# The rotary add of an attention stage on VectorE instead of GpSimd

### What is the reference?

```python
def rope(x, positions):
    half = HEAD_DIM // 2
    ...
    x1, x2 = xf[..., :half], xf[..., half:]
    return jnp.concatenate([x1 * cos - x2 * sin, x2 * cos + x1 * sin], axis=-1).astype(x.dtype)

def moba_mixer(h, w_qkv, w_o):
    ...
    q = rope(qkv[:, :, 0], pos)
    k = rope(qkv[:, :, 1], pos)
    ...
    k_mean = jnp.mean(kb.astype(jnp.float32), axis=3)          # 8 blocks of 256 keys
    gate = jnp.einsum('bhsd,bhnd->bhsn', q.astype(jnp.float32), k_mean)
    ...
    _, sel = lax.top_k(gate, n_sel)                            # 3 past blocks, and the own one
```

### What does the change do?

VectorE does the add itself, right behind its three products, after waiting for their completion. The loop of adds in GpSimd's program is gone; its weight loads stay.

```diff
@@ def dve_rope(e, h, u):
         e.tensor_tensor(out=r2[0:64, k % 2, :], in0=bank_of("unit", h, u)[64:128, :], in1=sinT[64:128, cols], op=ALU.mult).then_inc(r2_ok.sem, 1)
         e.tensor_tensor(out=r2[64:128, k % 2, :], in0=bank_of("unit", h, u)[0:64, :], in1=sinT[0:64, cols], op=ALU.mult).then_inc(r2_ok.sem, 1)
         e.tensor_tensor(out=r1[:, k % 2, :], in0=bank_of("unit", h, u)[:, :], in1=cosT[:, cols], op=ALU.mult).then_inc(r1_ok.sem, 1)
+        e.wait_ge(r2_ok.sem, r2_ok.at[h, u])
+        e.wait_ge(r1_ok.sem, r1_ok.at[h, u])
+        e.tensor_tensor(out=(qT if UNITS[u][0] == "q" else kT)[h % 2][:, cols], in0=r1[:, k % 2, :], in1=r2[:, k % 2, :],
+                        op=ALU.add).then_inc(rope_ok.sem, 1)
@@ def pool_program(e):
         for h in HEADS:
             load_through(("Wqk%d" % h, 0))
-            for u in ropes_of(h):
-                kind, tt = UNITS[u]
-                k = ROPE[h, u]
-                e.wait_ge(r1_ok.sem, r1_ok.at[h, u])
-                e.wait_ge(r2_ok.sem, r2_ok.at[h, u])
-                e.tensor_tensor(out=(qT if kind == "q" else kT)[h % 2][:, ts(tt)], in0=r1[:, k % 2, :], in1=r2[:, k % 2, :],
-                                op=ALU.add).then_inc(rope_ok.sem, 1)
             load_through(("Wvh%d" % h, 0))
```

### What does the profiler show before the change?

One profiled execution on the slowest core, in us unless ns is written; L12 is line 12 of the kernel. 1 busy time (PEld: TensorE's weight loads), 2 busy tenths in 40 slices (PEclk: granted clock), 3 DMA queues, 4 the chain that ended last, 5 costly groups with the idle time before them and its releaser, 6 DMA issues.

```text
span 1801.5 us, 30022 instructions; the slowest of 8 cores (1793.2 to 1801.5 us)
## 1 busy us (share of the span) xinstructions
PE 1684.4 (94%) x9455; PEld 836.1 (46%) x9632; DVE 1268.6 (70%) x2048; ACT 996.4 (55%) x1719; POOL 178.6 (10%) x233
## 2 busy tenths in 40 slices
PE   5999999999999999999888879888799999999996
PEld 1454445444444444444465554665434444444442
DVE  4366427439994399954878876887689982699926
ACT  3742384139881088834356541656569960488713
POOL 0011101100000000000322220221000000000000
PEclk9999999999999999999999989999999999999998
DMA  8545534812222322260122222323022122222205
GB/s 214 106 60 93 113 64 66 125 34 36 38 35 33 55 36 36 33 120 7 32 48 53 48 45 55 52 57 58 1 37 46 33 32 38 47 41 39 46 12 187
DMA packets 45545, 103.99 MB, mean 58 GB/s; under 512 B 3728, under 2 KB 16016, under 8 KB 44752
## 3 DMA queue, kind: packets, MB, share of 16 engines
q0 software_dynamic: 23040, 68.17, 24.1%
q1 hardware_dynamic: 22352, 33.90, 6.7%
HBM read 159.59 MB, written 10.62 MB: 94 GB/s over the span
## 4 chain that ended last, share of the span: by engine, by line
PE 79%; DVE 9%; issue 6%; DMA 3%; ACT 2%; DVEq 0%; ACTq 0%; SPq 0%; POOL 0%; POOLq 0%
PE pb L702 17%; PE pair L702 16%; PE pair L722 10%; PE pb L722 7%; PE pair L629 6%; PE pair L664 4%; PE pair L615 4%; PE pb L819 3%; PE pb L778 2%; PE pb L615 2%; DMA mrep2d<-maskrows 2%; DVE r L1276 2%; PE pb L582 2%; DVE r L1275 2%; PE pb L664 2%
## 5 line engine op out<-in xcount | busy, mean ns | idle before, releaser
L702 PE MATMUL pb<-yT,wslot 128*128 128x512 bf16 x1380 | 309.9, 379 | 2.5 <-DVE yT L1163 0.9
L702 PE MATMUL pair<-yT,wslot 128*128 128x512 bf16 x1380 | 309.8, 379 | 1.5
L1231 DVE SCALAR_TENSOR_TENSOR tu<-au,cst,tu 128x512 f32<-128x512 f32 x352 | 262.7, 746 | 16.4 <-ACT tu L996 3.8
L1231 DVE SCALAR_TENSOR_TENSOR tg<-ag,cst,tg 128x512 f32<-128x512 f32 x352 | 261.9, 744 | 5.3 <-ACT tg L996 4.9
L1038 ACT ACTIVATE pT<-pair 128x1024 bf16<-128x1024 f32 (+1 forms) x160 | 150.2, 939 | 161.1 <-PE pair L854 158.3
L702 PEld LDWEIGHTS pb<-yT,wslot 128*128 128x128 bf16 x1408 | 137.7, 98 | 167.9 <-issue 2.4
L702 PEld LDWEIGHTS pair<-yT,wslot 128*128 128x128 bf16 x1408 | 137.8, 98 | 166.0
L1398 POOL DMA_DIRECT2D wslot<-wts x148 | 83.3, 564 | 1242.6 <-PE pb L702 621.8
L912 ACT ACTIVATE sqb<-hT 128x512 bf16<-128x512 f32 x132 | 77.5, 622 | 214.5 <-DVE hT L1239 86.9
L991 ACT ACTIVATE ag<-pair 128x512 f32<-128x512 f32 x88 | 52.7, 599 | 149.3 <-PE pair L702 149.3
L722 PE MATMUL pair<-actT,wslot 128*128 128x512 bf16 x603 | 134.4, 379 | 0.7
(11 more groups left out here) (137 smaller groups left out, 2397.2 us busy)
## 6 DMA issues: line engine op xcount, KB each, us to landing
wslot<-wts POOLq DMA_DIRECT2D x84, 512.0 KB, 5.3
wslot<-wts POOLq DMA_DIRECT2D x40, 256.0 KB, 3.9
wslot<-wts POOLq DMA_DIRECT2D x24, 352.0 KB, 4.3
hT<-xT SPq DMA_DIRECT2D x8, 1024.0 KB, 9.8
mrep<-maskrows SPq DMA_DIRECT2D x16, 384.0 KB, 7.9
outT<-hT SPq DMA_DIRECT2D x3, 2048.0 KB, 6.9
mrep<-maskrows SPq DMA_DIRECT2D x8, 512.0 KB, 5.4
wxd<-wts POOLq DMA_DIRECT2D x8, 352.0 KB, 8.3
```

The source lines that it names most:

```text
L702: mm = e.matmul(pb[bank], lhsT=wu[:, k, b, :], rhs=yT[:, k, ts(tt)], start=k == 0, stop=k == 7)
L1231: e.scalar_tensor_tensor(out=t[:, i, :], in0=a[:, lo:lo + 512], scalar=cw(l, chunk, k), in1=t[:, i, :], op0=ALU.mult, op1=ALU.add).then_in ...
```

### How fast was the old version?

| what | value |
| --- | --- |
| median of 3 runs | 1806.59 us (1803.14 to 1830.55) |
| time of the profiled execution | 1803.02 us |
| span of its slowest core | 1801.5 us |
| TensorE busy | 1684.4 us (94%) |
| VectorE busy | 1268.6 us (70%) |
| ScalarE busy | 996.4 us (55%) |
| GpSimd busy | 178.6 us (10%) |

### What was predicted before the run?

TensorE, busy 94% of the span, was the first limit and VectorE the second in the heads. From 1806.6 us, gains of perhaps 5 to 8 us and losses of 3 to 8 nearly cancel: 1804 us, between 1792 and 1819.

### Did it help?

New time over old: 1.0095, so slower.

| | before | after |
| --- | --- | --- |
| ratio of times, 95% interval | 1 | 1.0095 (1.0068 to 1.0122) |
| median of 7 runs each | 1830.55 us (1803.14 to 2002.99) | 1825.16 us (1819.02 to 1873.05) |
| the profiled execution | 1803.02 us | 1825.16 us |
| span of its slowest core | 1801.5 us | 1823.6 us |

The kernel became slower by about 1%, some 17 us (0.0095 x 1806). In several of the seven executions before the change and in one after it some cores ran at a lower granted clock and the time was longer; the medians contain them, and every ratio here leaves them out.

A forecast was written before the change was run, and what follows sets the result against it.

The forecast's parts named there:

- The sum of VectorE's time: VectorE gains 48 to 51 us of adds, loses 39 us of stalls, ending with some 10 us more work.
- the add now sits ahead of the same masks, but is shorter (0.75 against 1.27 us): VectorE's queue in the heads: the add precedes masks TensorE waits for, 11.2 us in all, but takes less time.
- 39 us for 64 adds: Mask and small gate stalls under GpSimd's adds, about 34 us in the stretch with 56 adds; all should go.
- gains of 5 to 8 us and losses of 3 to 8: Balance for the whole kernel: perhaps 5 to 8 us gained, 3 to 8 us lost, nearly cancelling.
- the 11.2 us of direct waits: TensorE's waits for masks in which the stalls sat, 11.2 us in all.
- The forecast's slower case: VectorE's queue is the heads' path, all 64 adds on it, stalls hidden: about 1855 us; over 2% slower: 0.05.
- The rotated tile also comes about 0.6 us sooner: Rotary output: with the add on VectorE, the rotated tile is ready about 0.6 us earlier.
- The gates' operations start one add later, some 3 us: Gate operations on VectorE start one add later, seven times, a loss of some 3 us.

### Why was the prediction wrong?

The forecast was 1804 us (1792 to 1819), no change beyond 2%; measured was a slowdown of 0.95% (0.68 to 1.22%), 1825.16 us. The main cause: the adds stand in VectorE's queue directly ahead of the normalize, the masks and the gate's operations for which TensorE waits. With the same adds issued one step later, behind those operations, the kernel took 0.999 of the time before instead of 1.0095, 19 us less. That move also spared the adds the wait for their own products; with the wait taken from 49 of the 56 adds and the place kept, the ratio stayed at 1.01.

**The sum of VectorE's time held.** The forecast said that VectorE would gain 0.75 to 0.8 us for each add and get some 39 us of stalls back. In the seven heads that hold 56 of the adds, the adds took 38.8 us plus 5.8 us of waits, and the bfloat16 masks and the gate's ranks lost 41 us of stall (the large masks went from 1061 to 684 ns, the small ones from 509 to 286, the ranks from 538 to 226). VectorE's busy time there went from 276.05 to 274.04 us. That the 39 us came so near is in part luck: the 56 adds of the stretch from which it was scaled included the first head's eight, which stall nothing, and the 64 to which it was scaled included them too. The Trainium skill, page "SBUF — State Buffer", section "Who interferes with whom", says that a VectorE instruction with two inputs in SBUF contends with a GpSimd instruction that reads SBUF, and that one with a single SBUF input, outside the two-port modes, does not. By that rule the masks would be stalled and the normalize, which reads one input from PSUM, would not; the trace agrees (425 ns for the normalize, with GpSimd's adds and without).

**The step that failed** was "the add now sits ahead of the same masks, but is shorter (0.75 against 1.27 us)". It compared lengths and took a stall and an add in the queue to be alike. Under GpSimd's add VectorE went on with everything that reads PSUM, the normalize (425 ns with and without it) and the next unit's products; only a mask or a rank that met the add was stalled. The add on VectorE holds up everything behind it, every time, by 0.8 us. On the slowest core TensorE's wait for the normalized tile went from 6.6 to 12.8 us, that for the gate from 17.7 to 18.9, and that for masked tiles fell only from 11.2 to 10.3, where all stalls were gone; as a median of the cores it even rose, from 8.7 to 10.7. The seven heads grew by 13.3 us (350.5 to 363.8, median of the cores).

**A stretch was left out.** "39 us for 64 adds" gave the first head's eight adds a share of the stalls, but in its projections there is no mask to stall, so there is nothing to get back: the heads began at 889.3 us before the change and at 888.9 with no add at all. A unit there took 2.2 us before and 2.96 after, and the heads began 5.8 us later. With those eight adds back on GpSimd alone, they began at 889.7 us as before, and the ratio was 1.0063.

**Both sides of the balance were too small.** The forecast had gains of 5 to 8 us and losses of 3 to 8. With the add left out on both engines the kernel took 0.9835 of the time before: GpSimd's adds with their stalls had cost about 30 us (23 to 37), far more than the 11.2 us of direct waits that the forecast started from. The adds on VectorE, measured from the same kernel, cost about 47 us. The forecast's slower case, 49 us, had the price of the adds right and wrongly gave nothing back.

**"The rotated tile also comes about 0.6 us sooner"** brought nothing that was seen: issuing the adds a step later is faster. "The gates' operations start one add later, some 3 us" was a real term and too small: TensorE's wait for the gate's mask was 18.9 us with the change, 13.5 with no add and 14.0 with the adds behind the gate's operations, so it cost some 5 us. Before the change the wait was 17.7 us, with GpSimd's add and the stalled ranks.

What stays open: in the profiled executions the part behind the last rotation is 4.3 us longer (medians of the cores), though no instruction there is changed. It is between 555 and 561 us in the other kernels' profiles too, in no order that follows the adds. Nor is it shown by what way a stall of some 41 us became 23 us in the seven heads (350.5 less the 327.2 without adds). Of the 12.3 us by which they grew on the slowest core, 5.5 are not waits but more busy time of TensorE (308.20 to 313.66 us), with a granted clock of 0.97 instead of 0.98; what lowered it was not tested.

### What carries over to other kernels?

When work moves between engines, the sum of busy time says little: ask which operations stand behind the moved one in the queue, and who waits for them. Work that nobody needs soon belongs behind the operations that another engine waits for; here the same add cost 19 us less one step later. Stalls, adds and better placed adds of about the same sum on VectorE had different prices in the seven heads: 41 us of stalls cost 23 us (350.5 against 327.2 with no add), 45 us of adds and their waits cost 37 (363.8), and 38 us of the same adds behind the masks cost 16 (343.3). So the length of the queue counts, and the place counts about as much. A stall in a row of the profile (a mean far above the median) is not an instruction of that length, and a credit for stalls holds only in stretches that have such stalls.

### What did the runs show of the hardware?

A bfloat16 VectorE operation with both inputs in SBUF was stalled by GpSimd's add up to its end: 128 x 1024 masks went from 684 to 1061 ns in the mean, 128 x 256 masks from 286 to 509; one of these that started 0.14 us into an add took 1.28 us and ended 0.15 us after it. VectorE operations with one input from PSUM (the products at 684 to 693 ns, the normalize at 425 ns) took the same with and without it. An add that follows its own operands on VectorE started 0.10 to 0.11 us after the last product's end, where products that wait for nothing followed at 0.03 to 0.04 us and an add of the unit before started 0.08 us ahead of that end. Yet taking that wait away from 49 adds while they kept their place gave no gain in the ratio (1.01 against 1.0095, with some 6 us of other waits added).
